# Gate projection blocks placed between the steps of a gated linear attention scan, and decode states moved one sequence at a time

## What was changed

The gate's eight blocks are no longer a stage of their own: each is cut in two halves, gr0 to gr15, which stand between the steps of the scan, with their weight splits. Their SiLUs are gathered in three calls (si0 to si2). So that the rounded inputs in `hT` stay alive, the scan's buffers move into `xT`, whose contents go to DRAM early and come back behind the last o. Head outputs lie where the values were. Decode states use half the ring, four sequences at a time, each written out and followed by another singly. The first rounded weights of `gout` come after the scan.

```diff
+        od = carve("od", DC * NS).rearrange("p (c b) -> p c b", b=NS)
+        head_scale = [rstd2[:, 0:NP], cols("gvd", 0, NP)]
...
-        s0 = ring.rearrange("p s c n -> p (s c n)").rearrange("p (b h v) -> p b h v", b=NS, h=GH)
+        s0 = cols("ring", 4096, 4096).rearrange("p (b h v) -> p b h v", b=NS // 2, h=GH)
...
-        sT = cols("hT", 0, 2 * D).rearrange("p (s c v) -> p s c v", s=2, c=TT)
-        kdt2 = cols("hT", 2 * D, 2 * NP).rearrange("p (s c k) -> p s c k", s=2, c=TT)
-        at2 = cols("hT", 3 * D, 2 * NP).rearrange("p (s c i) -> p s c i", s=2, c=TT)
+        sT = cols("xT", 0, 2 * D).rearrange("p (s c v) -> p s c v", s=2, c=TT)
+        kdt2 = cols("xT", 2 * D, 2 * NP).rearrange("p (s c k) -> p s c k", s=2, c=TT)
+        at2 = cols("xT", 3 * D, 2 * NP).rearrange("p (s c i) -> p s c i", s=2, c=TT)
+        def head_out(h):
+            return gv[:, 0:TT, DV * h:DV * h + DV].rearrange("p c (v i) -> p v c i", v=2)
...
-        for n in range(DC):
-            product(("gr", n), n % 2)
-        GLA_STEPS = [(word[:2].strip("0123456789"), int(word[-1])) for word in
-                     ("kt0 at0 vb0 da2 u0 xp2 kt1 at1 vb1 db2 st0 "
-                      "o0 vb2 u1 xq2 dq2 sq0 om0 nr0 vb3 da3 xp3 st1 "
-                      "o1 kt2 at2 db3 vb4 u2 xq3 sq1 om1 vb5 nr1 kt3 at3 dq3 vb6 st2 "
-                      "hr0 o2 sq2 vb7 u3 om2 nr2 dd0 dt0 dm0 st3 o3 sq3 om3 nr3").split()]
-        HEAD_ROOT = {0: 2, 1: 3, 2: 4, 3: 6}
+        GLA_STEPS = [(word.strip("0123456789"), int(word.lstrip("abcdefghijklmnopqrstuvwxyz"))) for word in
+                     ("kt0 at0 gr0 da2 gr1 u0 xp2 kt1 at1 gr2 st0 db2 gr3 o0 u1 gr4 xq2 dq2 gr5 st1 gr6 kt2 at2 da3 gr7 "
+                      "o1 si0 u2 xp3 sq0 gr8 om0 st2 db3 nr0 vb0 gr9 sq1 vb1 om1 xq3 dq3 gr10 nr1 vb2 kt3 at3 gr11 si1 "
+                      "o2 vb3 sq2 u3 gr12 dp3 om2 gr13 st3 nr2 gr14 o3 sq3 gr15 om3 si2 vb4 hr0 vb5 nr3 vb6 vb7 "
+                      "dd0 dt0 dm0").split()]
+        order_of = lambda *names: {step: i + 1 for i, step in enumerate(step for step in GLA_STEPS if step[0] in names)}
+        squares_at, outs_at = order_of("sq", "dt"), order_of("o", "dt")
         for what, n in GLA_STEPS:
             if what in ("kt", "at", "u", "o", "om", "vb", "dt", "dm"):
                 product((what, n), {"at": 3, "u": 0, "o": 1, "dm": 3}.get(what, 2))
+            elif what == "gr" and n % 2 == 0:
+                product((what, n // 2), (n // 2 + 1) % 2)
...
+        def gla_slot(t):
+            return (t + 1) % 2
...
+            sp.wait_ge(x_ready, DC)
+            sp.dma_start(x_first, xT.rearrange("p c t -> p (c t)")).then_inc(x_spilled, 16)
             for t in range(2, TILE_GLA_OUT):
-                load_tile(t, t % 2)
+                load_tile(t, gla_slot(t))
+            sp.wait_ge(tile_used[1], TILE_GLA_OUT // 2)
+            sp.dma_start(s0, ins["state"][0:4, :, :, :].rearrange("b h k v -> k b h v")).then_inc(s0_in[0], 16)
+            for b in range(NS):
+                sp.wait_ge(s0_new, GH * (b + 1))
+                if b >= 2:
+                    sp.wait_ge(s0_out[b % 2], 16 * (b // 2))
+                sp.dma_start(outs[3].rearrange("l b h k v -> k (l b) h v")[:, b, :, :], s0[:, b % 4, :, :])\
+                    .then_inc(s0_out[b % 2], 16)
+                if b < 4:
+                    sp.wait_ge(od_full, b + 1)
+                    sp.wait_ge(s0_out[b % 2], 16 * (b // 2 + 1))
+                    if b >= 2:
+                        sp.wait_ge(s0_in[b % 2], 32 - 16 * (b % 2))
+                    sp.dma_start(s0[:, b, :, :], ins["state"][b + 4, :, :, :].rearrange("h k v -> k h v"))\
+                        .then_inc(s0_in[b % 2], 16)
+                if b == 3:
+                    load_tile(TILE_GLA_OUT, 0)
+            sp.wait_ge(full[1], where(("o", GH - 1))[1] + 1)
+            sp.wait_ge(gs_out[0], 32)
+            sp.wait_ge(gs_out[1], 32)
+            sp.dma_start(xT.rearrange("p c t -> p (c t)"), x_first).then_inc(x_spilled, 16)
             for g in range(2):
-                sp.wait_ge(tile_used[g], TILE_GLA_OUT // 2)
-                sp.dma_start(s0[:, 4 * g:4 * g + 4, :, :], ins["state"][4 * g:4 * g + 4, :, :, :].rearrange("b h k v -> k b h v"))\
-                    .then_inc(s0_in[g], 16)
-            for g in range(2):
-                sp.wait_ge(s0_new, GH * NS // 2 * (g + 1))
-                sp.dma_start(outs[3].rearrange("l b h k v -> k (l b) h v")[:, 4 * g:4 * g + 4, :, :],
-                             s0[:, 4 * g:4 * g + 4, :, :]).then_inc(s0_out[g], 16)
-                sp.wait_ge(s0_out[g], 16)
-                sp.wait_ge(od_full, g + 1)
-                load_tile(TILE_GLA_OUT + g, g)
+                sp.wait_ge(s0_out[g], 16 * NS // 2)
+            sp.wait_ge(od_full, NS)
+            load_tile(TILE_GLA_OUT + 1, 1)
...
-            for n in range(6 * 4):
+            for n in range(4 * 4 + 2):
...
+                elif what == "gr" and n % 2 and n // 2 + 2 < DC:
+                    gla_weights_rest(4 * 4 + 2 + n // 2)
                 elif what == "nr":
-                    pool.wait_ge(root_ready, HEAD_ROOT[n])
-                    o2, r2 = go[:, 2 * n:2 * n + 2, 0:NP], gr[:, 2 * n:2 * n + 2, 0:NP]
-                    nc.gpsimd.tensor_tensor(o2, o2, r2, ALU.mult).then_inc(og_ready, 1)
+                    pool.wait_ge(osq_ready, squares_at["sq", n])
+                    pool.wait_ge(gate_lin, GH + 1 + (1, 1, 2, 3)[n])
+                    nc.gpsimd.tensor_tensor(head_out(n), head_out(n), by_chunk(gr[:, 2 * n:2 * n + 2, 0:NP]), ALU.mult)\
+                        .then_inc(og_ready, 1)
...
                 elif what == "hr":
+                    pool.wait_ge(full[where(("gr", DC - 1))[0]], where(("gr", DC - 1))[1] + 1)
                     out_rest(0)
                     out_rest(1)
-                    out_weights_rest(0)
-            pool.wait_ge(go_rest_ready["last_head"], 2)
-            for n in range(1, DC):
+            for n in range(DC):
...
-            for n in range(DC):
-                act.wait_ge(h_ready, n + 1)
-                link(nc.scalar.activation(gr[:, n, :], gr[:, n, :], ACT.Silu))
-                if n + 2 < DC:
-                    gla_weights_high(18 + n)
+            act.wait_ge(x_spilled, 16)
...
+                elif what == "gr" and h % 2 and h // 2 + 2 < DC:
+                    s, k = where(("gr", h // 2))
+                    act.wait_ge(full[s], k + 1)
+                    gla_weights_high(4 * 4 + 2 + h // 2)
+                elif what == "si":
+                    first, last = ((0, 4), (4, 6), (6, 8))[h]
+                    act.wait_ge(h_ready, last)
+                    nc.scalar.activation(gr[:, first:last, :], gr[:, first:last, :], ACT.Silu).then_inc(gate_lin, 1)
                 elif what == "hr":
                     act.wait_ge(full[3], where(("at", 3))[1] + 1)
                     out_high(0)
                     out_high(1)
-                    act.wait_ge(tile_in[TILE_GLA_OUT % 2], 16 * (TILE_GLA_OUT // 2 + 1))
-                    out_weights_high(0)
+                    out_high(2)
                 elif what == "nr":
                     ps, fr = await_product(act, ("om", h))
                     if h >= 2:
                         act.wait_ge(on_ready, h - 1)
-                    nc.scalar.activation((rstd2 if h % 2 else rstd)[:, 0:NP], ps[:, 0, :], ACT.Sqrt,
-                                         bias=eps_col).then_inc(root_ready, 1)
+                    nc.scalar.activation(head_scale[h % 2], ps[:, 0, :], ACT.Sqrt, bias=eps_col).then_inc(root_ready, 1)
                     roots[0] += 1
                     act.wait_ge(root_ready, roots[0])
                     act.sem_inc(fr, 1)
                 elif what == "vb":
-                    if h % 4 == 0:
-                        act.wait_ge(s0_in[h // 4], 16)
+                    if h == 0:
+                        act.wait_ge(s0_in[0], 16)
+                    elif h >= 4:
+                        act.wait_ge(s0_in[h % 2], 16 * (h // 2 - h % 2))
...
-            out_weights_high(1)
-            out_weights_high(2)
             for v in range(2):
                 act.wait_ge(on_ready, GH + v)
-                nc.scalar.activation(go_part[0][:, 2 * GH - 2 + v, 0:NP], go[:, 2 * GH - 2 + v, 0:NP], ACT.Copy)\
-                    .then_inc(heads_high_ready, 1)
-            out_weights_high(3)
+                nc.scalar.activation(by_chunk(go_part[0][:, 2 * GH - 2:2 * GH, 0:NP])[:, v, :, :], head_out(GH - 1)[:, v, :, :],
+                                     ACT.Copy).then_inc(heads_high_ready, 1)
+            act.wait_ge(ogd_ready, 2)
+            nc.scalar.activation(go_part[0][:, :, NP:T], od, ACT.Copy).then_inc(heads_high_ready, 1)
+            act.wait_ge(tile_in[TILE_GLA_OUT % 2], 16 * (TILE_GLA_OUT // 2 + 1))
+            for n in range(4):
+                out_weights_high(n)
...
+                elif what == "gr" and n % 2:
+                    ps, fr = await_product(dve, ("gr", n // 2))
```

(139 more changed lines are left out.)

26 lines of the change are left out of this document (9 added, 17 removed).

## The program it belongs to

```python
def gla_mixer(h, s0, w_in, w_gate2, b_gate, g_out, w_out):
    z = h @ w_in
    q, k, v, r, gr = jnp.split(z, [...], axis=-1)
    log_alpha = jax.nn.log_sigmoid((gr @ w_gate2 + b_gate).astype(jnp.float32)) / GLA_TAU
    o, s = gla_scan(hk(q) * (GLA_DK ** -0.5), hk(k), v.reshape(B, T, GLA_HEADS, GLA_DV), hk(log_alpha), s0)
    o = rms_norm(o, g_out).reshape(B, T, GLA_DV_TOT).astype(h.dtype)
    return (o * jax.nn.silu(r)) @ w_out, s
```

## Baseline

| what | value |
|---|---|
| time, median of 3 runs | 1783.78 us (1780.93 to 1784.07) |
| the profiled execution | 1783.89 us, its span 1782.0 us |
| mean granted clock of PE | 0.972 of full speed |
| PE busy over the span | 1649.2 us (93%) |
| DVE, ACT, POOL busy | 1107.3, 824.6, 440.6 us |
| shares of the chain that ended last | PE 74%, DVE 12%, ACT 9%, issue 3% |

### One profiled run, no edit

One profiled execution on the slowest core, in us unless ns is written; L12 is line 12 of the kernel. 1 busy time (PEld: TensorE's weight loads), 2 busy tenths in 40 slices (PEclk: granted clock), 3 DMA queues, 4 the chain that ended last, 5 costly groups with the idle time before them and its releaser, 6 DMA issues.

```text
span 1782.0 us, 33628 instructions
## 1 busy us (share of the span) xinstructions
PE 1649.2 (93%) x13711; PEld 1524.8 (86%) x13711; DVE 1107.3 (62%) x1646; ACT 824.6 (46%) x1371; POOL 440.6 (25%) x368
## 2 busy tenths in 40 slices
PE   7999779999999998999798898798988999999997
PEld 6989648999999996999688797576755999999997
DVE  6061567777676765575776864777523776757673
ACT  4253444444444542333455543777763352626261
POOL 4344344000000003444222221697912100000000
PEclk9999979999999999999999899899999999999999
DMA  4212132232313131421321210001285222223121
GB/s 181 75 68 95 51 139 107 95 110 81 134 55 141 47 141 64 157 73 48 119 107 57 86 60 1 1 2 49 96 357 211 111 80 95 96 95 111 78 95 48
DMA packets 26149, 170.15 MB, mean 95 GB/s; under 512 B 2154, under 2 KB 13978, under 8 KB 16234
## 3 DMA queue, kind: packets, MB, share of 16 engines
q1 hardware_dynamic: 23434, 133.31, 20.0%
q0 software_dynamic: 2592, 35.13, 5.2%
HBM read 156.26 MB, written 12.17 MB: 95 GB/s over the span
## 4 chain that ended last, share of the span: by engine, by line
PE 74%; DVE 12%; ACT 9%; issue 3%; POOL 0%; DMA 0%; ACTq 0%; DVEq 0%; SPq 0%; PEldq 0%
PE slot L2916 19%; PE slot L2677 17%; PE slot L2845 15%; PE slot L3033 3%; PE slot L2868 3%; PE slot L2646 2%; ACT phase L1711 2%; PE slot L3041 2%; PE slot L3011 1%; PE slot L3127 1%; PE slot L3142 1%; ACT phase L1725 1%; PE slot L3115 1%; DVE xt_rest L2406 1%; PE slot L2721 1%
## 5 line engine op out<-in xcount | busy, mean ns | idle before, releaser
L2845 PE MATMUL slot<-h_high,w_high 128*128 128x260 f32 x784 | 222.0, 283 | 1.7 <-DVE normed_x L2212 1.7
L2845 PE MATMUL slot<-h_high,w_rest 128*128 128x260 f32 x784 | 221.5, 283 | 0.0
L2845 PE MATMUL slot<-h_rest,w_high 128*128 128x260 f32 x784 | 221.4, 282 | 0.0
L2916 PE MATMUL slot<-u_high,w_high 128*128 128x260 f32 x1024 | 206.7, 283 | 0.0
L2916 PE MATMUL slot<-u_rest,w_high 128*128 128x260 f32 x1024 | 205.7, 282 | 0.0
L2916 PE MATMUL slot<-u_high,w_rest 128*128 128x260 f32 x1024 | 205.4, 282 | 0.0
L2916 PEld LDWEIGHTS slot<-u_high,w_rest 128*128 128x128 f32 x1024 | 157.8, 188 | 0.0
L2916 PEld LDWEIGHTS slot<-u_high,w_high 128*128 128x128 f32 x1024 | 157.4, 188 | 0.4
L2916 PEld LDWEIGHTS slot<-u_rest,w_high 128*128 128x128 f32 x1024 | 157.6, 188 | 0.0
L1027 POOL TENSOR_TENSOR pw_rest<-weights,pw_high 128x1024 fp32r<-128x1024 f32 x18 | 43.3, 2408 | 442.8 <-ACT pw_high L1347 426.3
L2845 PEld LDWEIGHTS slot<-h_high,w_high 128*128 128x128 f32 x784 | 147.8, 188 | 3.2 <-DVE normed_x L2212 2.3
(11 more groups left out here) (462 smaller groups left out, 4514.2 us busy)
## 6 DMA issues: line engine op xcount, KB each, us to landing
weights<-in_wt SPq DMA_DIRECT2D x47, 2048.0 KB, 7.8
weights<-in_state SPq DMA_DIRECT2D x2, 2048.0 KB, 8.3
out<-weights SPq DMA_DIRECT2D x2, 2048.0 KB, 8.3
weights<-in_w SPq DMA_DIRECT2D x2, 2048.0 KB, 9.4
out<-phase SPq DMA_DIRECT2D x6, 512.0 KB
x_rows<-residual SPq DMA_DIRECT2D x1, 2080.0 KB, 8.3
residual<-x_rows SPq DMA_DIRECT2D x1, 2080.0 KB, 10.7
phase<-in_x_prompt SPq DMA_DIRECT2D x2, 1024.0 KB, 6.9
```

The source lines that it names most:

```text
L2845: last = mm(bank, weights[w][:, KH * half + k, :], h_part[m][:, of_h, k, :], start=start and k == 0 and w == 0 and m == 0, stop=k == KH - ...
L2916: last = mm(ps[:, a, 0:HT], w[:, k, :], m[:, k, HT * a:HT * a + HT], start=k == 0 and w is high and m is x_high, stop=k == DC - 1 and w is ...
```

## Measured

New time over old: 1.013, so slower.

The changed kernel took 1805.86 us (median of 4, 1805.09 to 1807.70) against 1783.24 us before: a ratio of 1.013, with a 95% interval of 1.0113 to 1.0148. It is slower by 22.6 us. The profiled executions span 1803.6 and 1782.0 us.

The account below looks back on a forecast made before the run. TensorE was taken to bound the gate blocks and engine chains the scan. Filling the gaps would cut 135 us to about 122 (46.4 + 40 + 8 + 27.5), saving 13: forecast 1771 us, range 1758 to 1783.

Parts of the forecast that it names:

- the first weights and the zeros in the open: Behind the decode normalisation: first output weights, then zero products, no longer hidden; 3.5 + 5 us of the tail.
- That PE alone bounds the gate blocks and engine chains bound the scan: Gate blocks: TensorE alone, about 46.4 us; the 83.80 us scan: chains from engine to engine, some 24.5 us idle.
- The stretch up to the last gate half: Gate halves among scan steps: gates 46.4 us, other PE work about 40, stalls from weight splits and shared banks about 8.
- at full clock the same work: In the scan: PE's 59.29 us at clock 0.84 would take about 50 at full clock; the slow clock costs another 9.
- the rival named ahead: Six of eight gate blocks wait 4 us each for weight splits: 24 us, giving 1794 us; chance of slower 0.13.
- The tail: Behind the last gate half: updates and last normalisation, decode normalisation, first output weights, zeros; 15 + 4 + 3.5 + 5 = 27.5 us.
- the 15 us: Behind the last gate half: four decode updates, ACT scaling, three head roundings, last normalisation; 15 us, 10 of it PE work.
- the decode normalisation: In the tail, behind the decode updates and the last normalisation: about 4 us.
- The forecast's sum for the kernel before: From the start of the gate blocks: gates 46.4, scan 83.8, zeros 5.0, together 135 us.
- the spill and reload of the residual fit beneath: Residual transfers, 2 MB each way, should fit under the stretch from the gate blocks' start, about 122 us.

## Review

### Why the prediction was wrong

The forecast was 1771 us, faster by 12; the kernel took 1805.9 us, slower by 22.6.

**The main cause** is that the first operands of the output projection are rounded behind the scan instead of beside it: with the gates in front of the scan, this late rounding alone cost 26.9 us. The gate products need the rounded inputs until their last half, and the rests of the heads are written over just these inputs; the first weights of the output projection need the ring slot of the last gate blocks. With gate halves in the scan, the rounding of the output projection's first operands moved behind the scan. There PE has nothing else to do. Two kernels show what it costs, both with the gates in front of the scan and the same memory and transfers: with the first weights, the third head and the decode outputs rounded late, 1806.5 us; rounded where they had been, 1779.6 us. The difference is 26.9 us, where the forecast charged 3.5 + 5 us for the first weights and the zeros in the open and counted three roundings of heads in the tail's 15 us. With the gate halves in the scan the early rounding was not run, so its share there is not measured by itself. Leaving the late rounding and only taking the gates out of the scan changed nothing that could be told from noise (1806.5 against 1805.9 us), so interleaving bought almost nothing in return: the projection began at 295.2 us with it and at 297.3 us without.

**That PE alone bounds the gate blocks and engine chains bound the scan** was right: in the kernel before the gate's 384 matmuls took 46.5 us, and the first 40 us of the interleaved stretch (145 to 186 us) ran with almost no gap.

**The stretch up to the last gate half** was put at 94.4 us (46.4 for the gates, 40 for other work, 8 of stalls). It took 107.4 us. PE stood still for 107.36 - 92.89 = 14.5 us, and was busy for 92.9 instead of 86.4 us, at a clock of 0.90: the step "at full clock the same work" failed. The stalls were not waits for weight splits, the rival named ahead, but waits for ACT (5.0 us for a head's square, behind a SiLU and an exponential with a table load of 1.28 us each) and for VectorE, whose order has a 3.37 us reciprocal root ahead of a decode update.

**The tail** was put at 27.5 us, with 15 us for the updates and the normalisation; it took 42.6 us (252.66 to 295.22). The term that failed is the 15 us: four updates, three rounded heads and the last normalisation took 28.4 us (252.66 to 281.07), while the decode normalisation with the rest of the rounding (4.4 us, put at 4), the first weights (3.7, put at 3.5) and the zeros (6.0, put at 5) came out near their sizes. The 15 us assumed that these parts overlap. The product, the update on VectorE and the read of a decode state follow one another, about 4 us for the three of them, at a PE clock near one half. The fifth update's product waited 7.7 us for a PSUM slot, one of the buffers of PE's products, that the last mean square held, as ACT came to it only after two states and three heads. Orders alone helped little: with the last normalisation first the kernel took 1802.3 us, with three updates in front of the last gate half 1803.9 us, because the same chain on VectorE then held PE up earlier. With the zeros run inside the last wait, for the first split weights, the kernel took 1797.9 us, with these weights split directly behind the last update 1801.1 us. In both, PE's last wait was for VectorE's subtractions, and these were slow: one of 64 columns, 0.22 us in the kernel before, took 2.3 us there, and 2.36 us in the changed kernel, where nothing waited for it, each time while POOL was splitting weights.

```profile
289.60 2.36 DVE L2063 TENSOR_TENSOR go_rest<-phase,go_high 128x64 fp32r<-128x64 f32 x1
```

```profile
273.95 0.22 DVE L2021 TENSOR_TENSOR go_rest<-phase,go_high 128x64 fp32r<-128x64 f32 x1
```

(The first is of the changed kernel, the second of the kernel before.) The Trainium skill, "SBUF — State Buffer", section "SBUF: two separate sides", says that VectorE with two SBUF inputs and GpSimd take turns at one pair of ports, each for a whole instruction. This trace agrees: one of POOL's splits of the changed kernel began at 289.09 us and the next at 291.84 us, and VectorE's subtraction, begun at 289.60, ended at 291.96 us.

**A term that the sum did not have** is the rest of the kernel: 1508.4 instead of 1502.1 us for the same program. The kernel before with 60 more products of zeros in that place kept its 1502.5 us; with 16.3 us of idle PE there instead, the rest took 1511.0 us. By these traces, and those of five other kernels with the late rounding (1509.6 to 1511.2 us), idle PE costs twice, once there and 6 to 9 us later, at a lower granted clock. It is not so in every execution: one of four with the idle PE took 1800.2 us, 16.3 us above the 1783.9 us of before, which is no more than the idle stretch itself. The sum of the three misses, 13.0 + 15.1 + 6.3, is 34.4 us of the 34.9 us between forecast and measurement. The forecast's sum for the kernel before, 135.2 us, was 134.2 us in the trace, as its 83.8 us for the scan hold the first 1.1 us of the zeros as well.

**That the spill and reload of the residual fit beneath** was right: the 1779.6 us kernel has both.

### What to carry to other kernels

Before a filler is put into a chain's gaps, ask what its inputs and buffers hold back: here 46 us of filler kept the next stage's first operands from being rounded, which gave up an overlap worth 22.7 us in the start of the next stage, and filling the gaps brought back 2 us of it. Count what remains behind the last filler as serial, each product, update and read by itself and at PE's lower clock: the tail took 42.6 us where 27.5 had been forecast. When two changes come together, put one back alone: here the decode states in half of the ring, which came with the interleaving, were harmless (1779.6 us with the old order and rounding, 1783.0 before).

### What the runs showed of the hardware

An idle stretch of PE can cost more than its length. In the traced executions of the kernel before, 12.8 us more of busy PE ahead of the output projection (zeros of 17.76 instead of 4.96 us) left the 1502 us behind it as they were; 16.3 us of idle PE made them 1511 us, and with the same matmuls PE was busy for 1419.9 instead of 1407.4 us. For the first 400 us of that stretch the granted clock was 1.00 in both; in the next 100 us it was 0.93 behind the idle PE and 0.98 behind the busy one. Why an idle stretch is felt so much later, and why not in every execution, was not found.

The same four float32 matmuls of 512 columns took 3.67 us where PE had just been idle for 2.3 us and the granted clock was 0.54 (the last mean square with gates ahead and late rounding), and 1.91 us where it was 1.00 (a mean square of the changed kernel): close to the two levels of 1.2 and 2.4 GHz. The Trainium skill, "TensorE: Matmul & The Clock Gate", section "What's actually happening", says that the throttled state is the default and activity releases it. The traces agree near the idle stretch (0.58 granted in the tail of the changed kernel, where PE was busy for 12.5 of 36.5 us); no run here shows what ties the idle stretch to the lower clock behind it.
